# Sparse attention scores as three products of high and low parts instead of one fp32 product

## What was changed

The scores of the three larger tiles of each unit (512, 384 and 256 keys) become three fp32r products of high and low parts; the smallest (128 keys) stays one fp32 product. The high parts are written by ScalarE (`high_of`), the low parts by GpSimd (`low_of`), in an order of twelve splits: `k00`, `q0`, `k10`, then the queries `q1` to `q7` (only their last three tiles, 384 columns), and between them `k01` and `k11`, where the first figure of a key split is win and the second kv. The split keys `k_hl` have one place for each win, so `k01` overwrites `k00` after its last use; the split queries have two places, used in turn. The first place of the queries lies in stage slot 2, so SyncE loads chunk 90 of the output weights, and all that follow it, only when all scores are done.

```diff
+        k_hl = at("k_hl", [P, 2, 2, S], F32R, RQ + 40960)
+        q_hi = [at(f"q_hi{b}", [P, S - P], F32R, offset) for b, offset in enumerate((RW + 8192, RX + 14336))]
+        q_lo = [at(f"q_lo{b}", [P, S - P], F32R, offset) for b, offset in enumerate((RW + 9728, RX + 26624))]
+        SPLITS = ("k00", "q0", "k10", "q1", "q2", "q3", "q4", "k01", "k11", "q5", "q6", "q7")
+        def split_at(of):
+            return SPLITS.index(of) + 2
+        def split_of(of):
+            if of[0] == "q":
+                h = int(of[1])
+                return nq[:, h, P:S], q_hi[h % 2][:, :], q_lo[h % 2][:, :]
+            win, kv = int(of[1]), int(of[2])
+            return nk[:, 2 * win + kv, :], k_hl[:, win, 0, :], k_hl[:, win, 1, :]
...
@@ SyncE, output weights
+                    if g == G_OUT and j == 2:
+                        sp.wait_ge(s_pe, 4 * (UF + 2 * NH))
...
@@ TensorE
             def nsa_scores(h, win):
-                kv = h // 4
-                scores(UF + 2 * h + win, lambda t: nq[:, h, P * t:P * (t + 1)],
-                       lambda n: nk[:, 2 * win + kv, 0:n])
+                u, kv = UF + 2 * h + win, h // 4
+                kh, kl = split_of(f"k{win}{kv}")[1:]
+                qh, ql = split_of(f"q{h}")[1:]
+                pe.wait_ge(split_lo, max(split_at(f"k{win}{kv}"), split_at(f"q{h}")))
+                for i, t in enumerate(TS):
+                    if u != UF:
+                        pe.wait_ge(s_max, 4 * (u - 1) + (i + 1 if i < 2 else 4))
+                    b, c0 = S_AT[t]
+                    n = P * (t + 1)
+                    o = PS[:, b, c0:c0 + n]
+                    if t == 0:
+                        last = mm(o, nq[:, h, 0:P], nk[:, 2 * win + kv, 0:P], start=True, stop=True)
+                    else:
+                        cols = slice(P * (t - 1), P * t)
+                        mm(o, qh[:, cols], kh[:, 0:n], start=True, stop=False)
+                        mm(o, qh[:, cols], kl[:, 0:n], start=False, stop=False)
+                        last = mm(o, ql[:, cols], kh[:, 0:n], start=False, stop=True)
+                    last.then_inc(s_pe, 1)
...
@@ ScalarE
+            def high_of(of):
+                src, high, _ = split_of(of)
+                f(high, src, ACT.Copy).then_inc(split_hi, 1)
...
+                    if g == 10 and j == 7:
+                        act.wait_ge(norm_done, 28)
+                        act.wait_ge(unf, 4)
+                        act.wait_ge(w_lo, 11 * GCH - 1)
+                        for of in SPLITS[:3]:
+                            high_of(of)
...
+            high_of("q1")
...
+                if step == 6:
+                    act.wait_ge(s_pe, 4 * (UF + 7))
+                    high_of("k01")
+                if step == 7:
+                    act.wait_ge(s_pe, 4 * (UF + 8))
+                    high_of("k11")
+                if win == 1 and h + 2 < NH:
+                    act.wait_ge(s_pe, 4 * (UF + 2 * h + 2))
+                    high_of(f"q{h + 2}")
...
@@ GpSimd
+            def low_of(of):
+                src, high, low = split_of(of)
+                pool.wait_ge(split_hi, split_at(of))
+                g.tensor_tensor(low, src, high.bitcast(F32), ALU.subtract).then_inc(split_lo, 1)
+            for of in SPLITS[:3]:
+                low_of(of)
...
+            low_of("q1")
             for h in range(NH):
                 if h >= 1:
                     sum_squares(UF + h - 1, ssn)
+                if h == 3:
+                    low_of("k01")
                 pool.wait_ge(y_hi, h + 1)
                 g.tensor_tensor(hlo[:, h, :], fq[:, h, :], hhi[:, h, :].bitcast(F32), ALU.subtract).then_inc(y_lo, 1)
+                if h == 3:
+                    low_of("k11")
+                if h + 2 < NH:
+                    low_of(f"q{h + 2}")
```

More of the change, by code:

```diff
@@ L267, in hybrid_layer @@
         h_full, h_hi, h_lo = sem("h_full"), sem("h_hi"), sem("h_lo")
-        ws_hi, ws_lo, small_pe = sem("ws_hi"), sem("ws_lo"), sem("small_pe")
+        split_hi, split_lo, small_pe = sem("split_hi"), sem("split_lo"), sem("small_pe")
         gates_e, z_done, fexp, forget_ready, gates_ready, gates_pe, gates_nat = (sem(n) for n in (
@@ L786, in small_columns @@
             def small_columns():
-                pe.wait_ge(ws_lo, 1)
+                pe.wait_ge(split_lo, 1)
                 pe.wait_ge(bank_free[7], uses(3))
@@ L1328, in project_in @@
                         act.wait_ge(small_in, 32)
-                        f(wsmall_hl[:, :, 0, :], wsmall[:, :, :], ACT.Copy).then_inc(ws_hi, 1)
+                        f(wsmall_hl[:, :, 0, :], wsmall[:, :, :], ACT.Copy).then_inc(split_hi, 1)
                     if g == 3 and j == 2:
@@ L1770, in project_in @@
                     if g == 2 and j == 6:
-                        dve.wait_ge(ws_hi, 1)
+                        dve.wait_ge(split_hi, 1)
                         v.tensor_tensor(wsmall_hl[:, :, 1, :], wsmall[:, :, :], wsmall_hl[:, :, 0, :].bitcast(F32),
-                                        ALU.subtract).then_inc(ws_lo, 1)
+                                        ALU.subtract).then_inc(split_lo, 1)
                     for step in small_steps.get((g, j), ()):
```

## The computation

```python
s_c = einsum(q, kc) * SCALE + bias       # compressed blocks of keys
s_s = einsum(q, k_selected) * SCALE + bias   # selected blocks (8 of 8: all of them)
s_w = einsum(q, k_window) * SCALE + bias     # sliding window of 512
o = g0 * softmax(s_c) @ v_c + g1 * softmax(s_s) @ v_s + g2 * softmax(s_w) @ v_w
```

## Baseline

| | |
|---|---|
| median of 3 runs | 2319.44 us (2316.25 to 2319.93) |
| profiled execution, its own time | 2319.59 us |
| its span, first to last instruction | 2317.4 us |
| sparse attention | about 634 to 760 us |
| mean granted clock of TensorE | 0.999 |

### Its profile

The page is one execution under the profiler, slowest core; times in us unless marked ns, Lnnn a source line. Parts: engine busy times, 40 slices in busy tenths (PEclk is TensorE's granted clock), DMA queues, the critical chain, the costliest instruction groups (busy, mean ns, idle before and its releaser), DMA issues.

```text
span 2317.4 us, 29183 instructions
## 1 busy us (share of the span) xinstructions
PE 2280.2 (98%) x10519; PEld 1866.1 (81%) x10519; DVE 1648.5 (71%) x2079; ACT 846.2 (37%) x1163; POOL 90.3 (4%) x80
## 2 busy tenths in 40 slices
PE   6999999999999999999999999999999999999999
PEld 5887886888876788788888888888888888888887
DVE  5878987586768543666777777786868686868684
ACT  4353325234146322443333333342424242424332
POOL 0011101111001000000000000000000000000000
PEclk9999999999999999999999999999999999999999
DMA  9977880877540233234544545454545353545452
GB/s 340 340 265 241 283 298 23 280 246 255 180 140 19 98 130 100 82 109 147 166 138 158 163 154 170 128 187 125 169 135 190 121 184 123 171 144 175 142 163 91
DMA packets 233745, 392.35 MB, mean 169 GB/s; under 512 B 16441, under 2 KB 108063, under 8 KB 232520
## 3 DMA queue, kind: packets, MB, share of 16 engines
q1 hardware_dynamic: 233672, 391.39, 52.1%
HBM read 382.93 MB, written 11.03 MB: 170 GB/s over the span
## 4 chain that ended last, share of the span: by engine, by line
PE 90%; DVE 4%; DMA 3%; SPq 1%; issue 1%; ACT 1%; DVEq 0%; ACTq 0%
PE PS L1118 12%; PE PS L1119 12%; PE PS L1120 12%; PE PS L1175 7%; PE PS L1176 7%; PE PS L1177 7%; PE PS L697 6%; PE PS L699 6%; PE PS L698 6%; DMA ada_first<-in_ada_w 2%; PE PS L866 2%; PE PS L706 2%; PE PS L704 2%; PE PS L705 2%; PE PS L842 2%; DVE acc_first L1692 1%
## 5 line engine op out<-in xcount | busy, mean ns | idle before, releaser
L1539 ACT ACTIVATE whi<-stage 128x1024 fp32r<-128x1024 f32 x368 | 390.3, 1063 | 713.3 <-PE PS L1120 339.2
L2122 DVE TENSOR_TENSOR wlo<-stage,whi 128x1024 fp32r<-128x1024 f32 x368 | 448.8, 1222 | 114.6 <-PE PS L1120 110.9
L1118 PE MATMUL PS<-whi,xc_hi 128*128 128x512 f32 x1216 | 477.2, 392 | 0.9 <-DVE wlo L2122 0.4
L1120 PE MATMUL PS<-whi,xc_lo 128*128 128x512 f32 x1216 | 474.1, 390 | 0.0
L1119 PE MATMUL PS<-wlo,xc_hi 128*128 128x512 f32 x1216 | 473.9, 390 | 0.0
L1647 DVE TENSOR_TENSOR wlo<-stage,whi 128x1024 fp32r<-128x1024 f32 x136 | 170.6, 1255 | 205.0 <-ACT whi L1299 204.8
L697 PE MATMUL PS<-hhi,whi 128*128 128x512 f32 x768 | 307.3, 400 | 2.9 <-DVE hlo L1652 1.3
L1299 ACT ACTIVATE whi<-stage 128x1024 fp32r<-128x1024 f32 x136 | 144.1, 1061 | 430.7 <-PE PS L699 304.9
L699 PE MATMUL PS<-hhi,wlo 128*128 128x512 f32 x768 | 299.8, 390 | 0.0
L698 PE MATMUL PS<-hlo,whi 128*128 128x512 f32 x768 | 299.5, 390 | 0.0
L2173 DVE SCALAR_TENSOR_TENSOR xT<-PS,mod,xT 128x512 f32<-128x512 f32 x176 | 132.0, 750 | 220.5 <-PE PS L1177 220.5
(11 more groups left out here) (304 smaller groups left out, 2504.3 us busy)
## 6 DMA issues: line engine op xcount, KB each, us to landing
stage<-in_ffn_w_up SPq DMA_DIRECT2D x168, 512.0 KB, 4.3
ada_ring<-in_ada_w SPq DMA_DIRECT2D x128, 512.0 KB, 5.0
stage<-in_ffn_w_gate SPq DMA_DIRECT2D x128, 512.0 KB, 3.9
stage<-in_ffn_w_down SPq DMA_DIRECT2D x88, 512.0 KB, 4.7
stage<-in_w_in SPq DMA_DIRECT2D x80, 512.0 KB, 6.3
ada_first<-in_ada_w SPq DMA_DIRECT2D x64, 512.0 KB, 6.9
stage<-in_w_out SPq DMA_DIRECT2D x32, 512.0 KB, 3.8
xnat<-in_x SPq DMA_DIRECT2D x4, 1024.0 KB, 7.9
```

Of the source, the lines that this page charges most:

```text
L1118: mm(PS[:, b, :], x_hi, w, start=start, stop=False)
L1120: return mm(PS[:, b, :], x_lo, w, start=False, stop=stop)
L1539: f(whi_of(p).rearrange("p k n -> p (k n)"), slot_of(p), ACT.Copy).then_inc(w_hi, 1)
L2122: v.tensor_tensor(wlo[:, p % NW, :, :].rearrange("p k n -> p (k n)"), slot_of(p), whi_of(p).rearrange("p k n -> p (k n)").bitcast(F32), AL ...
```

## Forecast, written ahead of the run

TensorE, busy 98%, bounds the kernel, but in sparse attention VectorE and ScalarE hand tiles back and forth with it. Shifts of +6.1 and clock falls of +4.8 make +10.9 us on 2319.59: 2330.5 us, range 2323 to 2333.

## On the chip

Run time went up by 0.52%.

The changed kernel takes 2331.74 us (median of six runs), the kernel before, beside it, 2319.16. One of the six took 3864.75 us at a mean granted clock of 0.557; the other five lie between 2329.76 and 2333.24 with a median of 2330.74, and only they are in the ratio: 1.0052, with a 95% interval of 1.0041 to 1.0063, so 9.5 to 14.6 us slower. The forecast was 2330.5. The profiled execution took 2332.75 us.

The account below looks back on a forecast made before the run.

Parts of the forecast that it names:

- The products: TensorE's scores of one unit: 1.75 us instead of 2.16, saving 0.41 us a unit.
- Rival 5: Each narrow product costs as much as a wide one, 2.26 us a unit: 2334 us, chance 4 in 100.
- Where the saving arrives: Sparse attention: units 0 to 2 bring -1.23 us, unit 5 -0.41, units 13 to 15 -1.23, the others nothing.
- The port: GpSimd's low parts of q2 and q4 block VectorE's compressed-weight products on the shared SBUF path, 0.9 us each.
- Rival 2: No collision between GpSimd and VectorE: 2327.8 us with the clock's fall (13 in 100), 2322.9 without (6).
- k01: Its split comes late in ScalarE's step 6; TensorE waits before unit 8's scores, delaying unit 6's values: +3.8 us.
- k11: Its split follows weight chunk 88's and collides with VectorE's subtraction; TensorE waits before unit 9's scores: +2.4 us.
- VectorE idle, and the second fall: VectorE waits for unit 8's transposes, 6.7 against 5.54 us: +1.15; the clock's fall at the second wait adds 2.4.
- The clock: TensorE runs at half clock for about 4.8 us after each of two waits, losing 2.4 us each: +4.8.
- Rival 1: Clock holds: at both waits 2325.7 us (13 in 100), at one 2328.1 us (12 in 100).
- The savings at the end: Units 13, 14 and 15, where TensorE sets the pace again: -1.23 us.
- the shift at unit 7: Early savings against two VectorE delays: -1.23 + 0.9 - 0.41 + 0.9 = +0.2 us.

Follow-up runs that it names:

- e4: Changed kernel with all splits made in place but unread, the scores being the plain fp32 products of the kernel before: ratio 1.0011 to the kernel before.
- e3: Changed kernel with 22 and 18 unread products in TensorE's waits before the scores of units 8 and 9: ratio 1.0041 to the kernel before.
- e1: Changed kernel with both key splits, k01 and k11, moved to the end of ScalarE's step 5: ratio 1.0010 to the kernel before.
- e7: e1 with six unread products in TensorE's wait for the compressed probabilities: ratio 1.0010 to the kernel before.
- e5: Changed kernel with own places for k01 and k11, both split at the end of ScalarE's step 4: ratio 1.0001 to the kernel before.
- e2: Changed kernel with only k01's split moved to the end of ScalarE's step 5: ratio 1.0028 to the kernel before.
- e6: e5 with the low parts of q1, q2 and q4 moved clear of VectorE's chain: ratio 0.9990 to the kernel before.
- e10: e6 run again unchanged, beside e9 on one chip: ratio 0.9991 to the kernel before.
- e9: e6 with the scores of all four tiles as the plain fp32 products of the kernel before: ratio 0.9992 to the kernel before.

## Looking back

### Why the prediction was right

It was right in its size and in both mechanisms: the two waits and the clock that falls in them. That it lies 0.2 us from the median of 2330.74 is luck: the stage is 0.77 us longer than it was worked out, and the five runs spread over 3.5 us. Step by step, in the trace after:

- **The products** cost 1.79 us in unit 0, not 1.75 (0.227, 0.175 and 0.12 each, 0.22 for the fp32 tile): narrow ones are a little dearer than their columns. They save 0.37 there, not 0.41. Rival 5 is out. That three products cost less than one has its reason in the price of a pass: the two records of a 512-column fp32 product take 0.86 us (the values from 741.26), so each is worth nearly two fp32r products of 0.227; "two passes" counts the records, not their time.
- **Where the saving arrives.** The first compressed transposes begin at 677.37 - 2.51, 0.10 earlier than before, where -1.23 + 0.9 = -0.33 was forecast; then the clock falls, unit 4 is 1.16 late, most of it is taken up by slack, and unit 5 is 0.27 late. The second compressed softmax begins exactly where it did (forecast 0.74 earlier). So the copy of unit 6's transposes comes 0.77 late (711.45 - 2.51 against 708.17), not 0.2.
- **The port.** VectorE's two products take 0.75 us longer, not 0.9. Rival 2 is out. The Trainium skill, "SBUF — State Buffer", Who interferes with whom, says that a VectorE instruction with two SBUF inputs contends with a GpSimd instruction that reads SBUF, and that whoever comes first holds the shared ports for its whole instruction. The rows agree: the product of 705.50 in e4 took 1.42 us, starting 0.11 behind a subtraction of 1.00. I had counted only the collisions on two spots; q1's beside the hidden layer cost 0.3 more.
- **k01.** Unit 8's scores were forecast 5.0 us later than before and are 5.5; VectorE's first tile of unit 9, which holds k01's delay, k11's and one clock fall, was forecast at +8.6 and is at 727.95 - 2.51 against 716.20, +9.24.
- **k11.** GpSimd's subtraction waited out VectorE's weight subtraction as forecast: 2.01 us from 724.20, beside VectorE's 1.45 from 723.64.
- **VectorE idle, and the second fall.** It waits 3.19 us for unit 8's transposes, and unit 10's first tile is at 736.79 - 2.51 against 721.74, +12.54; forecast +12.15.
- **The clock.** 4.8 forecast for the two restarts, 4.55 by e3. Rival 1 is out.
- **The savings at the end**: 1.23 forecast, 12.6 to 11.67 from unit 11 on, 1.0.
- **The held-back output weights** cost nothing: e1 has them, and its end is as long as before's.

The sum was +10.9; the stage has +11.67. The step that was mis-sized is "the shift at unit 7": +0.77 instead of +0.2. The fall of the clock behind the compressed probabilities was not in it. I had looked only for waits of many microseconds, and had not asked what a wait of 1.0 us becomes when the operation ahead of it gets longer and the scores ahead of it shorter: 1.0 + 0.75 + 0.37 = 2.1 us, and behind such a wait the clock fell in three of five profiles. By e7 that was worth 0.45 us; the rest may be the smaller saving of a unit and q1's collision, which were not tried apart. VectorE's wait, forecast as 6.7 against 5.54 us of work and the second fall on top, in the trace after:

```profile
735.58 0.69 DVE L1929 COPY probT<-PS 128x512 f32<-128x512 f32 x1 [3.19 <-PE PS L878]
...
736.79 0.68 DVE L1913 CUSTOM_DVE_ANT_0 prob<-PS,rel 128x512 f32<-128x512 f32 x1
```

### What to carry to other kernels

When an operand gets a prepared copy in a reused buffer, find the moment when the buffer's last reader is done and the moment when the preparing engine is idle, and put the preparation there: the same instructions one step earlier were worth 10 of the 12 us here. Price a new wait of TensorE as the wait plus the slow restart behind it; here that added some 2.3 us to each of two waits of about 5. And count such a saving only where it reaches the chain: 16 units of 0.37 us, 5.9 us of TensorE's work, came to about 1.9 us of the stage in the best schedule, since the other engines were then waited for longer.

### What the runs showed of the hardware

The clock can fall behind short waits of TensorE, and the length of the wait alone doesn't decide. Seven kernels had the same wait of 1.89 us (1.88 in e1) at the hidden layer: the clock fell behind it in e4 and e5, not in the changed kernel, e1, e2, e3 and e7 (granted clock 1.00 there). Of the five waits of 2.13 us (2.12 in e2) at the compressed probabilities, three were followed by a fall (the changed kernel, e1, e2) and two not (e3, e5). The waits of 2.23 and 2.22 us ahead of unit 6's values in e1 and e7 kept it, and so did those of 1.92 and 1.93 there in e2 and e5, and all waits of 1.8 us and less inside the stage. One difference between these places shows in the timelines, and no run here tried it: transposes run right before the hidden layer's wait and right behind the one for the compressed probabilities, while the waits that always kept the clock lie between scores and values. "TensorE: Matmul & The Clock Gate" in the Trainium skill, What's actually happening, says that the monitor of the engine's activity isn't reset when a kernel starts, and that the moment of its switching depends on where in its cycle the first product falls. If the same goes for where a wait falls, that would explain why one and the same wait is answered differently; this is my inference, and no run here shows the monitor itself.

The mean clock also goes with the spread of the runs. Of the kernel before, 33 executions (in the three batches) with a mean clock of 1.000 took 2316.75 us on average, 28 with 0.999 took 2318.25, and 20 with 0.998 2320.31. Executions of e6 and e10 with 1.000 (11 of them) took 2314.1, those of e9 (5) 2316.7: at equal clock the clean schedule is 2.6 us ahead of the kernel before, and e9 level with it. That comparison was made after the fact.
